# Low parts of the first weight slots by ScalarE and an adding DMA instead of VectorE

**Profiler page.** The page is one execution under the profiler, slowest core; times in us unless marked ns, Lnnn a source line. Parts: engine busy times, 40 slices in busy tenths (PEclk is TensorE's granted clock), DMA queues, the critical chain, the costliest instruction groups (busy, mean ns, idle before and its releaser), DMA issues.

```text
span 1341.5 us, 23146 instructions
## 1 busy us (share of the span) xinstructions
PE 1290.1 (96%) x9766; PEld 1178.2 (88%) x9766; DVE 816.1 (61%) x1356; ACT 632.0 (47%) x982; POOL 327.2 (24%) x180
## 2 busy tenths in 40 slices
PE   6999998999999999999999999999999999999996
PEld 5998855999999999999998988877797898998984
DVE  6999654455758266384556456465557673755745
ACT  4334387435436346253465245255364463552634
POOL 1001153355210201102544123114652102011040
PEclk9999999999999999999999999999999999999997
DMA  6320100132232332323321122212222233232311
GB/s 186 95 64 33 65 1 0 64 96 64 95 96 95 95 95 95 95 95 95 95 64 64 64 64 64 63 64 95 92 66 95 95 95 99 94 123 94 100 58 63
DMA packets 109031, 108.35 MB, mean 81 GB/s; under 512 B 8096, under 2 KB 106608, under 8 KB 108928
## 3 DMA queue, kind: packets, MB, share of 16 engines
q1 hardware_dynamic: 108528, 106.77, 24.8%
q10 hardware_dynamic: 400, 0.11, 0.0%
HBM read 104.77 MB, written 2.10 MB: 80 GB/s over the span
## 4 chain that ended last, share of the span: by engine, by line
PE 81%; DVE 8%; ACT 7%; issue 2%; DMA 1%; POOL 0%; SPq 0%; DVEq 0%; ACTq 0%
PE pb L808 44%; PE pb L1011 6%; PE pb L1013 6%; PE pb L1012 6%; PE pb L974 2%; PE pb L976 2%; PE pb L975 2%; PE pb L820 1%; PE pb L914 1%; PE pb L915 1%; PE pb L852 1%; PE pb L913 1%; PE pb L1248 1%; ACT wh L1464 1%; DMA x_tok<-in_x 1%
## 5 line engine op out<-in xcount | busy, mean ns | idle before, releaser
L669 POOL TENSOR_TENSOR wl<-raw,wh 128x2048 fp32r<-128x2048 f32 x41 | 189.9, 4633 | 699.5 <-ACT wh L1464 699.5
L808 PE MATMUL pb<-hidh,wh 128*128 128x264 f32 (+1 forms) x744 | 197.8, 320 | 0.2 <-DVE wl L2111 0.2
L808 PE MATMUL pb<-hidl,wh 128*128 128x264 f32 (+1 forms) x744 | 197.4, 320 | 0.0
L808 PE MATMUL pb<-hidh,wl 128*128 128x264 f32 (+1 forms) x744 | 197.2, 319 | 0.0
L1464 ACT ACTIVATE wh<-raw 128x2048 fp32r<-128x2048 f32 x73 | 139.3, 1908 | 88.8 <-DMA raw<-in_mlp_w_down 61.4
L808 PE MATMUL pb<-hh,wh 128*128 128x264 f32 (+1 forms) x584 | 149.8, 318 | 3.4 <-DVE qd L2753 1.6
L808 PE MATMUL pb<-hh,wl 128*128 128x264 f32 (+1 forms) x584 | 145.2, 310 | 0.0
L808 PE MATMUL pb<-hl,wh 128*128 128x264 f32 (+1 forms) x584 | 145.0, 310 | 0.0
L808 PEld LDWEIGHTS pb<-hidh,wh 128*128 128x128 f32 x744 | 123.7, 188 | 10.4 <-DVE wl L2111 0.6
L808 PEld LDWEIGHTS pb<-hidh,wl 128*128 128x128 f32 x744 | 123.4, 188 | 9.7
L808 PEld LDWEIGHTS pb<-hidl,wh 128*128 128x128 f32 x744 | 123.4, 188 | 9.6
(11 more groups left out here) (471 smaller groups left out, 3256.5 us busy)
## 6 DMA issues: line engine op xcount, KB each, us to landing
raw<-in_mlp_w_up SPq DMA_DIRECT2D x32, 1024.0 KB, 5.3
raw<-in_mlp_w_down SPq DMA_DIRECT2D x32, 1024.0 KB, 5.1
raw<-in_w_in_c SPq DMA_DIRECT2D x16, 1024.0 KB, 5.3
raw<-in_w_in_ab SPq DMA_DIRECT2D x8, 1024.0 KB, 5.7
raw<-in_w_out_ab SPq DMA_DIRECT2D x4, 1024.0 KB, 5.0
raw<-in_w_out_c SPq DMA_DIRECT2D x4, 1024.0 KB, 5.1
x_tok<-in_x SPq DMA_DIRECT2D x2, 1024.0 KB, 7.9
raw<-in_s_w_glu SPq DMA_DIRECT2D x1, 1024.0 KB, 5.4
```

The lines of the kernel that those rows point to most:

```text
L669: pool.tensor_tensor(wl[:, c % RING, :], raw[:, c % RING, :], wh[:, c % RING, :].bitcast(F32), ALU.subtract).then_inc(w_lo, 1)
L808: mm = pe.matmul(pb[:, bank + b, 0:z_ - a], lhs, rhs[:, a:z_], start=first and hi and k == 0, stop=last and k == len(todo) - 1)
```

**Timings so far.**

| | us |
|---|---|
| median of 3 runs | 1346.62 |
| lowest and highest | 1344.17, 1349.06 |
| the profiled execution | 1343.57 |
| its span | 1341.5 |
| TensorE busy in the span | 1290.1 (96%) |
| VectorE busy | 816.1 (61%) |
| ScalarE busy | 632.0 (47%) |
| GpSimd busy | 327.2 (24%) |
| mean DMA | 81 GB/s |

**Computes.**

```python
def reference(x, meta, w_in_ab, ...):
    h = jnp.concatenate([jnp.broadcast_to(meta, ...), x], axis=1)
    for layer in range(DEPTH):
        if layer % 2 == 0:
            proj = h @ w_in_ab[e]
            u = proj[..., :S5_WIDTH]
            qkv = proj[..., S5_WIDTH:].reshape(bn, seq_len, 3, SB_HEADS, SB_HEAD_DIM)
            a_out = s5_mixer(u, ...)
            b_out = stick_breaking_attention(qkv[:, :, 0], qkv[:, :, 1], qkv[:, :, 2])
            mix = jnp.concatenate([a_out, b_out], axis=-1) @ w_out_ab[e]
        ...
        h = layer_norm(ALPHA * h + mix, ...)
        hid = jnp.square(jax.nn.relu(h @ mlp_w_up[layer] + mlp_b_up[layer]))
        h = layer_norm(ALPHA * h + hid @ mlp_w_down[layer] + mlp_b_down[layer], ...)
    return h[:, N_META:, :]
```

**Change tried.** For slots 1 to 7 ScalarE writes the negated raw slot, rounded to float32r, into `wl` right after the high part (that is minus the high part), and a DMA that GpSimd issues adds the slot's columns from DRAM to it. VectorE no longer makes these seven low parts. TensorE waits for the DMA in place of VectorE.

```diff
-LOWS_DVE = [*range(1, GLU), GLU + 1, GLU, *[STAGES[f"down0{q}"][0] + j for q in range(4) for j in range(2)],
+LOWS_DMA = [*range(1, GLU)]
+LOWS_DVE = [GLU + 1, GLU, *[STAGES[f"down0{q}"][0] + j for q in range(4) for j in range(2)],
...
@@ gpsimd
+            def low_dma(c):
+
+                pool.wait_ge(w_neg, LOWS_DMA.index(c) + 1)
+                pool.dma_start(wl[:, c % RING, :].rearrange("p (k n) -> p k n", k=KC),
+                               w_in_ab[0].rearrange("(k p) n -> p k n", p=P)[:, :, 256 * c:256 * (c + 1)], accum_op=ALU.add).then_inc(w_lo_dma[c % RING], 16)
...
             low(0)
+            for c in LOWS_DMA:
+                low_dma(c)
@@ tensor
-                if c in LOWS_DVE:
+                if c in LOWS_DMA:
+                    pe.wait_ge(w_lo_dma[c % RING], 16 * (LOWS_DMA.index(c) // RING + 1))
+                elif c in LOWS_DVE:
@@ scalar
                 if c < NSLOTS:
                     act.wait_ge(w_in[c % RING], 16 * (c // RING + 1))
                     act.activation(wh[:, c % RING, :], raw[:, c % RING, :], ACT.Copy).then_inc(w_hi, 1)
+                if c in LOWS_DMA:
+                    act.wait_ge(w_hi, c + 1)
+                    act.activation(wl[:, c % RING, :], raw[:, c % RING, :], ACT.Copy, scale=-1.0).then_inc(w_neg, 1)
@@ vector
-            low(1)
...
-            low(2)
...
-            low(3)
...
-            powers_times(wc, 5, co[:, 0], co[:, 1], True, wc_ready, lambda: low(4))
+            powers_times(wc, 5, co[:, 0], co[:, 1], True, wc_ready)
...
-                if n == 8:
-                    low(5)
-                if n == 64:
-                    low(6)
...
-            low(GLU - 1)
```

More of the change, by code:

```diff
@@ L103 @@
 G = STAGES["g"][0]
-LOWS_DVE = [*range(1, GLU), GLU + 1, GLU, *[STAGES[f"down0{q}"][0] + j for q in range(4) for j in range(2)],
+LOWS_DMA = [*range(1, GLU)]
+LOWS_DVE = [GLU + 1, GLU, *[STAGES[f"down0{q}"][0] + j for q in range(4) for j in range(2)],
             *range(G + 2, G + 6), *[STAGES[f"down1{q}"][0] + j for q in range(4) for j in range(2)]]
-LOWS_POOL = [c for c in range(NSLOTS) if c not in LOWS_DVE and c not in QUAD_SLOTS]
+LOWS_POOL = [c for c in range(NSLOTS) if c not in LOWS_DVE and c not in LOWS_DMA and c not in QUAD_SLOTS]
 def products_before(k, m):
@@ L395, in trunk @@
         w_lo_dve = sem("w_lo_dve")
+        w_neg = sem("w_neg")
+        w_lo_dma = [sem(f"w_lo_dma_{r}") for r in range(RING)]
         c_copied = sem("c_copied")
```

**Forecast.** The prediction took TensorE to set the pace, 11.5 us a slot, with VectorE's low parts beside the path. Stalls of 12 us for an 11 us DMA plus 1.9 us by ScalarE gave 14 us, so 1360 us, range 1347 to 1392.

**Effect.** The kernel now needs 0.75% more time.

The changed kernel took 1356.18 us, the median of 5 runs (1353.97 to 1359.24). The kernel before, run beside it, took 1348.99 us (median of 5). The ratio is 1.0075, with a 95% interval of 1.0056 to 1.0095: about 10 us slower. The two medians lie only 7.2 us apart; most executions of the kernel before lie near 1343.5 or near 1349 us (granted clock over the span 0.991 and 0.987), and its median is in the upper group. The two profiled executions have spans of 1341.5 and 1353.1 us, 11.6 us apart.

The account below looks back on a forecast made before the run.

Parts of the forecast that it names:

- VectorE's 16 us buy next to nothing: Slots 1 to 7: the 16 us of VectorE work removed stand beside TensorE's path, so removing them saves almost no time.
- 7 us are left for the DMA: Ring slots: the negated slot is ready some 4.4 us into TensorE's 11.5 us slot, leaving 7 us for the DMA.
- slots 2, 4 and 6 wait and slots 3 and 5 do not: TensorE's ring slots: with a DMA of 10 us, slots 2, 4 and 6 each wait about 3 us.
- The DMA's length, taken at 11 us: Adding DMA issued by GpSimd: likeliest about 11 us, from an estimate of 8 to 14 us based on twice a plain load.
- the 12 us of stalls: TensorE's waits for the adding DMAs: 12 us in the likeliest case, out of 9 to 15 us.
- 14 us: Whole kernel, likeliest case: 12 us of stalls and 1.9 us by ScalarE, 14 us in all, so 1360 us.
- The case of a DMA of 20 us: Ring slots: if the adding DMA takes 20 us, some 50 us are added to the kernel's time.
- The 1.9 us by ScalarE's pass for slot 7: Just ahead of the copy at 99.24 us, before the mixer: ScalarE's second pass adds about 1.9 us straight on the path.
- a DMA which also reads and adds its target takes longer than a plain load: Low parts' DMA: a plain load of the megabyte lands in 5.7 us, the adding one in 8 to 14 us.
- nothing behind gives the stalls back: Stages after the ring slots: TensorE is busy to the end, so the 9 to 15 us of stalls stay.

**Why the prediction was right, and which terms were off.**

The main cause of the measured 10 us: the low part of every second slot now lands 2.2 to 2.4 us after TensorE has asked for it, because an adding DMA of 9.1 us stands behind two passes of ScalarE, together longer than the 11.5 us that TensorE spends on a slot. That it is the lateness was shown by starting the same passes and the same DMAs one tile earlier: the kernel then took 1348.1 us, ratio 1.0005. From the first copy of stage "uqk" to the load of `w_glu`, the stretch that the change lengthens, the excess fell with it from 10.97 to 1.80 us. A shorter DMA did as much: with its addition left out it landed in 6.2 us, and the excess was 0.99 us.

The excess adds up. The waits at slots 1, 2, 4 and 6 are 0.29 + 2.19 + 2.25 + 2.43 = 7.16 us. Behind them slot 2 lasted 11.82 and slot 4 13.38 us instead of 11.52, and two tiles of "v" 4.40 and 3.95 us instead of 2.83 and 3.70: 3.98 us together. That is 11.14 of the 11.17 us by which the mixer's first products start later, counted from the first copy; 0.20 us of them are gone at the load of `w_glu`. Slot 2 kept its clock, so its 0.3 us are the start after a wait; the lower granted clock (0.50 at 107 to 109 us) accounts for some 3 us in all.

- That VectorE's 16 us buy next to nothing held. With these low parts left out altogether the mixer started at the very same distance from the first copy, and VectorE merely waited 17.87 us in place of 1.50 us.
- That 7 us are left for the DMA held: the negated slot was ready 4.4 us after the slot ahead had begun, and 2.2 to 2.4 us were missing for a DMA of 9.0 to 9.8 us. That slots 2, 4 and 6 wait and slots 3 and 5 do not held too.
- The DMA's length, taken at 11 us from twice a plain load, was sized too long: it measured 8.8 to 9.9 us, median 9.1. With 9.04 us the same sum, 4.35 us of ScalarE, 0.3 us to the issue and the DMA against 11.5 us, gives the 2.2 us that were seen; the 12 us of stalls were 7.2 us.
- The lower clock was not in the sum. After the waits at slots 4 and 6 the granted clock fell to 0.50 for a time, the lower level, and that gave some 3 us on top. It made up for more than half of the 4.8 us of stalls that were forecast and did not come. So 14 us against some 10 us looks closer than its terms, and that is luck.
- The case of a DMA of 20 us, put at some 50 us, was added up too high. By the sum above each pair of slots would wait 4.65 + 20 - 11.5 = 13.15 us, about 40 us over slots 1 to 6, an estimate. The upper end of the range rested on it; no run has so long a DMA.
- The 1.9 us by ScalarE's pass for slot 7, straight on the path, failed. With the second pass of ScalarE alone put into the kernel before, the same stretch grew by 0.99 us, for the copy behind it had 1.08 us of slack: it ended at 100.32 us, and TensorE came for it at 101.40 us. In the changed kernel it cost nothing: TensorE was late by then, and ScalarE stood idle for 1.26 us after that pass, waiting for TensorE's tile. The copy had been read as what releases TensorE, though TensorE was busy with a tile of "v" until 101.40 us.
- That a DMA which also reads and adds its target takes longer than a plain load held: the same transfer by the same queue without the addition landed in 6.2 us. The Trainium skill, "DMA: Bandwidth & Descriptors", section "SWDGE vs HWDGE vs iDMA", says that accumulating during a DMA can only be issued from GpSimd, so the queue comes with the addition. The traces put a price on each: without the addition 6.2 us by GpSimd's queue against 5.8 us for that run's loads of the raw slots by SyncE's (which go to a float32 tile and not to a float32r one), and 2.9 us more with the addition.
- That nothing behind gives the stalls back held, but for 0.3 us: the load of `w_glu` is 11.94 us later and the last stores 11.6 us.

**What to carry to other kernels.**

Before work is moved off an engine, look at what the next engine waits for: here VectorE's low parts were on nobody's path, and the latency of their replacement was. In a ring with a fixed lead the test is one sum, everything from the release of the slot to its last part against the time of one slot, and an early start can be worth nearly as much as a shorter transfer (1.80 against 0.99 us of excess here, where 10.97 us stood). A wait of TensorE of some two microseconds can cost some 1.6 us again in granted clock (slot 4: 13.38 us against the 11.82 us of slot 2), so take the slot after the wait from the trace, not only the wait.

**What the runs showed of the hardware.**

- A DMA of 1 MB from DRAM that adds to its target in SBUF landed 9.1 us after its issue (8.8 to 9.9), the plain one by the same queue in 6.2 us (6.1 to 7.3). It moved 199 GB/s where the plain one moved 297 GB/s (windows of 2 us with no other load under way), and GpSimd's issue took 1.54 us against 0.87 us.
- When adding DMAs overlapped raw loads, both stretched: to a median of 11.6 us (longest 13.2) from 9.1, and to a median of 9.2 us from 5.8 for the raw slots.
- Waits of TensorE of 2.25 and 2.43 us were followed by a granted clock of 0.50, one of 2.19 us at slot 2 was not, nor were those of 0.26 and 0.65 us. Which waits are followed by it stays open.
- The granted clock of the windows does not show every slow stretch: the first products of stage "uqk" start 0.44 us apart and not 0.24 in all the traces, while the windows there give 1.00 for the kernel before and the changed one and 0.50 for two of the others (23 to 27 us).
